# Routing the first token tile in the stage before, in a decoder step of 576 tokens on one core

### What is the reference?

```python
q = (xb @ w_query).reshape(tn, PEER_HEADS, 2, PK_HALF)
s = jnp.einsum('thkd,hknd->thkn', q, sub_keys).astype(jnp.float32)
top_s, top_i = lax.top_k(s, PK_TOPK)
cand_s = (top_s[:, :, 0, :, None] + top_s[:, :, 1, None, :]).reshape(tn, PEER_HEADS, PK_TOPK * PK_TOPK)
cand_i = (top_i[:, :, 0, :, None] * N_KEYS + top_i[:, :, 1, None, :]).reshape(tn, PEER_HEADS, PK_TOPK * PK_TOPK)
best_s, best_j = lax.top_k(cand_s, PK_TOPK)
experts = jnp.take_along_axis(cand_i, best_j, axis=-1)
gates = jax.nn.softmax(best_s, axis=-1).astype(xb.dtype)
act = jax.nn.gelu(jnp.einsum('thkd,td->thk', expert_u[experts], xb), approximate=False)
return jnp.einsum('thk,thkd->td', gates * act, expert_v[experts])
```

### What was edited?

In `front`, TensorE forms the scores of tile 0 between query products, ScalarE copies them, and VectorE routes the tile in 18 parts from the fifteenth query product on. Indices and gate values stand in two tensors (`ei0`, `gt0`) that `peer` reads. In `peer`, tile 0 has no scores and no routing. SyncE loads U's first tile and the activations, then tile 0's tokens, tile 4's queries, the keys, and only then U's second tile. GpSimd's first gather waits for the activations. Tile 4's scores come after four U tiles rather than eight. Three groups of semaphores of an earlier stage (`e_lf_in`, `e_k_in`, `e_v_in`) come from the pool that lives through the whole program. The diff, cut:

```diff
# front
+        ROUTE_AT = {14: (0,), 16: (1,), 17: (2,), 18: (3,), 19: (4,), 20: (5,), 21: (6,), 22: (7,), 23: (8,), 24: (9,), 25: (10,),
+                    26: (11,), 27: (12,), 28: (13, 14), 29: (15,), 30: (16,), 31: (17,)}
+                    if i == Q1 + RW - 1:
+                        sp.dma_start(sk[:, :, :], io["keysT"]).then_inc(sk_in, 16)
+                        sp.dma_start(iota[:, :], io["iota16"]).then_inc(sk_in, 16)
+                def scores(m):
+                    pe.wait_ge(q_out, m + 1)
...
+                    nc.tensor.matmul(acc[:, 4 + m // 4 % 2, m % 4 * NK:(m % 4 + 1) * NK], qo[:, m % 4, 0:P], sk[:, m, :],
+                                     start=True, stop=True).then_inc(scored, 1)
                         query(i)
+                        if 2 <= i - Q1 < NTL + 2:
+                            scores(i - Q1 - 2)
+                    for part in ROUTE_AT.get(i - Q1, ()):
+                        route(part)
# peer
-    SCORES_AT = {1: 1, 2: 4, 3: 7, 4: 11}
-    GATE_AT = {0: 1, 1: 3, 2: 6, 3: 10, 4: 14}
-    ROUTE_AT = {0: 1, 11: 2, 21: 3, 33: 4}
-    GATES_AT = {6: 0, 8: 1, 19: 2, 30: 3, 43: 4}
+    SCORES_AT = {1: 0, 2: 4, 3: 7, 4: 11}
+    GATE_AT = {0: 0, 1: 3, 2: 6, 3: 10, 4: 14}
+    ROUTE_AT = {1: 1, 11: 2, 21: 3, 33: 4}
+    GATES_AT = {0: 0, 8: 1, 19: 2, 30: 3, 43: 4}
             def _(sp):
-                for half in range(2):
-                    ks = slice(8 * half, 8 * half + 8)
-                    sp.dma_start(qt[:, ks, :], dr["qT"][ks, :, 0:P].rearrange("k p n -> p k n")).then_inc(q_first[half], 16)
-                    sp.dma_start(sk[:, ks, :], io["keysT"][:, ks, :]).then_inc(q_first[half], 16)
                 for e in range(2):
                     sp.dma_start(ut[:, e, :], io["u_tiles"][e].rearrange("p k n -> p (k n)")).then_inc(ut_in[e], 16)
                     if e == 0:
                         for q in range(4):
...
+                        sp.dma_start(x1[:, 0, :], dr["x1"][0:P, :]).then_inc(x1_in[0], 16)
+                        sp.dma_start(qt[:, :, 0:TS], dr["qT"][:, :, TP:T].rearrange("k p n -> p k n")).then_inc(q_in, 16)
+                        sp.dma_start(sk[:, :, :], io["keysT"]).then_inc(sk_in, 16)
                 sp.dma_start(iota[:, :], io["iota16"]).then_inc(const_in, 16)
                 sp.dma_start(tcol[:, :], io["tcol"]).then_inc(const_in, 16)
-                sp.dma_start(x1[:, 0, :], dr["x1"][0:P, :]).then_inc(x1_in[0], 16)
...
-                keys(1)
                 for half in range(2):
                     sp.dma_start(x1[half * TS:half * TS + TS, 1, :], dr["x1"][TP:T, :]).then_inc(x1_in[1], 16)
-                tiles(0, SCORES_AT[1] + 1)
                 keys(2)
-                tiles(SCORES_AT[1] + 1, SCORES_AT[2] + 1)
+                tiles(0, SCORES_AT[2] + 1)
-                scores(0)
...
+                dense(0, 4)
+                scores(1)
+                dense(4, 8 * SCORES_AT[2])
...
-                for part in range(6):
-                    route(0, part)
                 residual(0, 16)
                 tl.clear_last(pool)
-                pool.wait_ge(routed, 1)
+                for q in range(4):
+                    pool.wait_ge(xT_in[q], 16)
                 for k in range(PICKS):
-                    gather(k, io["expert_u"], ei[:, 0, k:k + 1])
+                    gather(k, io["expert_u"], ei0[:, k:k + 1])
```

More of the change, by code:

```diff
@@ L821, in mamba_and_samples @@
         v_new_in = tl.sem("e_v_new_in")
-        lf_in = tl.sem("e_lf_in")
-        k_in = [tl.sem(f"e_k_in{s}") for s in range(RK)]
-        v_in = [tl.sem(f"e_v_in{s}") for s in range(RV)]
+        lf_in = tl.pool_sem("e_lf_in")
+        k_in = [tl.pool_sem(f"e_k_in{s}") for s in range(RK)]
+        v_in = [tl.pool_sem(f"e_v_in{s}") for s in range(RV)]
         q_out = tl.sem("e_q_out")
@@ L1364, in _, with front @@
                         new_scores(g + 1)
-def front(nc, tl, io, dr):
+def front(nc, tl, io, dr, ei0, gt0):
     NTL = D // P
@@ L1387, in front @@
         xa, = over(("f_xa", [P, KA, T]))
-        qo, = over(("f_qo", [P, 4, NX1]))
+        qo, sk, s1, tv, ti, tf, bv, bi, ba, bf, ex, ef, iota = over(
+            ("f_qo", [P, 4, NX1]), ("f_sk", [P, 2 * PH, NK]), ("f_s1", [P, 2 * PH, NK]), ("f_tv", [P, 2 * PH, TOPK]),
+            ("f_ti", [P, 2 * PH, TOPK], U32), ("f_tf", [P, 2 * PH, TOPK]), ("f_bv", [P, PH, TOPK]), ("f_bi", [P, PH, TOPK], U32),
+            ("f_ba", [P, PH, TOPK], U32), ("f_bf", [P, PH, TOPK]), ("f_ex", [P, 2, PICKS]), ("f_ef", [P, PICKS]), ("f_iota", [P, TOPK]))
         mixH, = over(("f_mixH", [P, KT, T], F32R))
@@ L1442, in front @@
         q_out = tl.sem("f_q_out")
+        sk_in = tl.sem("f_sk_in")
+        scored = tl.sem("f_scored")
+        s_copied = tl.sem("f_s_copied")
         q_stored = [tl.pool_sem(f"f_q_stored{k}") for k in range(4)]
@@ L1578, in query @@
                     last.then_inc(item_done, 1)
+                def scores(m):
+                    pe.wait_ge(q_out, m + 1)
+                    if m == 0:
+                        pe.wait_ge(sk_in, 32)
+                    if m == 8:
+                        pe.wait_ge(s_copied, 1)
+                    nc.tensor.matmul(acc[:, 4 + m // 4 % 2, m % 4 * NK:(m % 4 + 1) * NK], qo[:, m % 4, 0:P], sk[:, m, :],
+                                     start=True, stop=True).then_inc(scored, 1)
                 for i in range(ITEMS):
@@ L1661, in copy_query, with copy_scores @@
                         act.wait_ge(q_stored[m % 4], 16 * (m // 4))
+                        act.wait_ge(scored, min(m - 3, NTL))
                     nc.scalar.copy(qo[:, m % 4, 0:hi - lo], acc[:, m % 4, 0:hi - lo]).then_inc(q_out, 1)
+                def copy_scores(half):
+                    act.wait_ge(scored, 8 * half + 8)
+                    nc.scalar.copy(s1[:, 8 * half:8 * half + 8, :].rearrange("p a b -> p (a b)"),
+                                   acc[:, 4:6, :].rearrange("p a n -> p (a n)")).then_inc(s_copied, 1)
                 split_xa(0)
@@ L1672, in _ @@
                         split(i + 1)
+                    if i in (Q1 + 10, Q1 + 18):
+                        copy_scores((i - Q1 - 10) // 8)
                     if i < M2:
@@ L1798, in x1_lo, with route, best8, where8 @@
                                     ALU.subtract).then_inc(x1_split, 1)
+                def route(part):
+                    four = [P, PH, TOPK, TOPK]
+                    eq = s1[:, :, :].rearrange("p (h k) (a b) -> p h (k a) b", k=2, b=TOPK)
+                    narrow = lambda i: s1[:, i, :]
+                    wide = lambda i: s1[:, 2 * i:2 * i + 2, :].rearrange("p a b -> p (a b)")
+                    def best8(src, lo, hi, vals, at):
+                        for i in range(lo, hi):
+                            v.max(vals[:, i, at:at + 8], src(i))
+                        dve.drain()
+                    def where8(src, lo, hi, vals, idx, at):
+                        for i in range(lo, hi):
+                            v.max_index(idx[:, i, at:at + 8], vals[:, i, at:at + 8], src(i))
+                        dve.drain()
+                    def strike8(src, lo, hi, vals):
+                        for i in range(lo, hi):
+                            v.match_replace(src(i), vals[:, i, 0:8], src(i), LOW)
+                        dve.drain()
+                    if part in (0, 3):
+                        half = part // 3
+                        dve.wait_ge(s_copied, half + 1)
+                        best8(narrow, 8 * half, 8 * half + 8, tv, 0)
+                        where8(narrow, 8 * half, 8 * half + 8, tv, ti, 0)
+                    if part in (1, 4):
+                        half = part // 4
+                        strike8(narrow, 8 * half, 8 * half + 8, tv)
+                        best8(narrow, 8 * half, 8 * half + 8, tv, 8)
+                    if part in (2, 5):
+                        half = part // 5
+                        where8(narrow, 8 * half, 8 * half + 8, tv, ti, 8)
+                    if part == 5:
+                        v.tensor_copy(tf[:, :, :], ti[:, :, :])
+                    if part == 6:
+                        halved = tv[:, :, :].rearrange("p (h k) a -> p h k a", k=2)
+                        v.tensor_tensor(eq, halved[:, :, 0, :].unsqueeze(3).to_broadcast(four),
+                                        halved[:, :, 1, :].unsqueeze(2).to_broadcast(four), ALU.add)
+                        dve.drain()
+                    if part == 7:
+                        best8(wide, 0, 4, bv, 0)
+                        where8(wide, 0, 4, bv, bi, 0)
+                    if part == 8:
+                        strike8(wide, 0, 4, bv)
+                        best8(wide, 0, 4, bv, 8)
+                    if part == 9:
+                        where8(wide, 0, 4, bv, bi, 8)
+                        best8(wide, 4, 8, bv, 0)
+                    if part == 10:
+                        where8(wide, 4, 8, bv, bi, 0)
+                        strike8(wide, 4, 8, bv)
+                    if part == 11:
```

(75 more changed lines are left out.)

### What did one profiled run look like?

One profiled execution on the slowest core, in us unless ns is written; L12 is line 12 of the kernel. 1 busy time (PEld: TensorE's weight loads), 2 busy tenths in 40 slices (PEclk: granted clock), 3 DMA queues, 4 the chain that ended last, 5 costly groups with the idle time before them and its releaser, 6 DMA issues. The chain is left out here.

```text
span 5258.6 us, 61057 instructions
## 1 busy us (share of the span) xinstructions
PE 3984.0 (76%) x24165; PEld 3204.5 (61%) x24165; DVE 3327.4 (63%) x4454; ACT 933.3 (18%) x1274; POOL 1476.5 (28%) x1641
## 2 busy tenths in 40 slices
PE   8999999999968887999998999999999700000000
PEld 7999999999955666997896555555555400000000
DVE  2323333343336666334445977879788799999998
ACT  2222232232222233223341000000000000000000
POOL 0000000000044441000010222222222377777774
PEclk9999999999978888999999999999999855555555
DMA  4332332333269996326566999999999999999998
GB/s 158 115 129 96 104 111 96 109 101 104 80 235 353 346 356 248 110 102 219 165 222 222 418 421 418 396 418 421 421 420 421 394 403 410 409 410 410 409 410 330
DMA packets 339992, 1462.12 MB, mean 278 GB/s; under 512 B 87268, under 2 KB 116356, under 8 KB 199928
## 3 DMA queue, kind: packets, MB, share of 16 engines
q0 software_dynamic: 175328, 995.65, 46.9%
q1 hardware_dynamic: 133608, 430.42, 22.9%
q10 hardware_dynamic: 30768, 32.11, 1.8%
HBM read 1362.71 MB, written 94.75 MB: 277 GB/s over the span
## 5 line engine op out<-in xcount | busy, mean ns | idle before, releaser
L2242 DVE SCALAR_TENSOR_TENSOR i_acc<-i_row,i_cf,i_acc 128x2048 f32<-128x2048 f32 x571 | 1344.8, 2355 | 156.7 <-DMA i_row<-in_expert_v,i_ei 120.4
L2049 PE MATMUL i_p_h<-i_xT,i_ut 128*128 128x384 f32 x4096 | 1322.0, 486 | 0.0
L2049 PEld LDWEIGHTS i_p_h<-i_xT,i_ut 128*128 128x128 f32 x4096 | 778.8, 190 | 540.8 <-DMA i_xT<-tmp_x1T 0.3
L2358 POOL DMA_INDIRECT i_row<-in_expert_v,i_ei x576 | 545.9, 948 | 635.5 <-DVE i_acc L2242 511.2
L265 PE MATMUL a_acc<-a_xh,a_wh 128*128 128x288 f32 x3104 | 672.4, 298 | 18.5 <-DVE a_xl L491 13.4
L265 PE MATMUL a_acc<-a_xh,a_wl 128*128 128x288 f32 x3104 | 665.6, 296 | 0.0
L265 PE MATMUL a_acc<-a_xl,a_wh 128*128 128x288 f32 x3104 | 665.0, 296 | 0.0
L265 PEld LDWEIGHTS a_acc<-a_xh,a_wh 128*128 128x128 f32 x3104 | 499.7, 189 | 30.0 <-issue 27.8
L2233 DVE CUSTOM_DVE_ANT_0 i_row<-i_row,i_acc 128x2048 f32<-128x2048 f32 x192 | 433.7, 2286 | 126.0 <-DMA i_row<-in_expert_u,i_ei 124.1
L265 PEld LDWEIGHTS a_acc<-a_xl,a_wh 128*128 128x128 f32 x3104 | 500.8, 189 | 0.0
L265 PEld LDWEIGHTS a_acc<-a_xh,a_wl 128*128 128x128 f32 x3104 | 500.8, 189 | 0.0
(11 more groups left out here) (314 smaller groups left out, 5337.8 us busy)
## 6 DMA issues: line engine op xcount, KB each, us to landing
i_ut<-in_u_tiles SPq DMA_DIRECT2D x128, 1024.0 KB, 9.6
a_w<-in_w_in SPq DMA_DIRECT2D x97, 1024.0 KB, 4.9
f_w<-in_w_out SPq DMA_DIRECT2D x32, 1024.0 KB, 5.1
f_w<-in_w_query SPq DMA_DIRECT2D x32, 1024.0 KB, 5.2
tmp_Ha<-i_ho ACTq DMA_DIRECT2D x128, 192.0 KB, 9.2
tmp_uT<-a_out POOLq DMA_DIRECT2D x65, 288.0 KB, 2.4
f_w<-in_w_bs SPq DMA_DIRECT2D x16, 1024.0 KB, 4.8
tmp_xcT<-f_cv POOLq DMA_DIRECT2D x32, 288.0 KB, 4.3
```

The lines of the kernel that those rows point to most:

```text
L2049: last = nc.tensor.matmul(p_h[:, e % 2, 0:ND], ut[:, e % RU, k * P:(k + 1) * P], xT[:, k, :], start=(k == 0), stop=(k == KT - 1))
L2242: v.scalar_tensor_tensor(acc, row[:, m % R, :], cf[:, j, k:k + 1], acc, ALU.mult, ALU.add).then_inc(row_used, 1)
L2358: pool.indirect_dma_start(row[:, m % R, :], None, table, bass.IndirectOffsetOnAxis(index, axis=0)).then_inc(row_in[m % R], 16)
```

### What were the times without the change?

| what | us |
|---|---|
| median of three runs | 5277.45 |
| lowest and highest | 5275.3, 5281.16 |
| the profiled execution's own time | 5260.49 |
| its span | 5258.6 |
| PE, DVE, POOL busy in the span | 3984.0, 3327.4, 1476.5 |
| query products, 2700 to 2750 us: PE, DVE busy | 50.00, 16.75 |
| experts, 3000 to 3200 us: PE, DVE busy; DMA moved | 198.84, 153.71; 421 GB/s |
| experts, 4400 to 4600 us: PE, DVE busy; DMA moved | 0.00, 188.10; 410 GB/s |

### What was predicted before the run?

DMA was taken to bound the experts' stage from its gathers, with TensorE busy throughout the U products; TensorE's 45 to 50 us loss moves picks from 4184.86 to about 4230, so 5277 + 43 = 5320 us, 8 times in 10 between 5276 and 5342.

### What happened to the run time?

New time over old: 1.0058, so slower.

The kernel became slower by about 0.6%: 5305.85 us median of five runs (5301.59 to 5323.67) against 5277.45 us (5274.31 to 5282.21). The ratio is 1.0058, 95% interval 1.0039 to 1.0076, or 21 to 40 us. The profiled execution took 5307.1 us, its span is 5305.4 us.

What follows compares the result with a forecast made beforehand.

Steps and rivals of the forecast that it cites:

- The last step of the sum: End of the kernel: the end moves with the picks, from 4184.86 to about 4230, giving 5277 + 43 = 5320 us.
- the 4 us of score matmuls: Query products: 16 score matmuls for tile 0 add some 4 us to TensorE.
- The reading that DMA moves 403 to 421 GB/s from 3000 us to the end: Experts' stage: DMA moves 403 to 421 GB/s, so the stage lives from the start of its gathers.
- the routing hides in the query products: Query products: VectorE had 33 of 50 us free beside them, so tile 0's routing hides there.
- earlier gathers only wait at the end of the U products: End of U products: gathers coming 30 us earlier only wait there, unless the products end earlier too.
- TensorE loses 45 to 50 us waiting for U's second tile, behind tile 4's queries: Start of U products: U's second tile lands near 2890 rather than the due 2841; TensorE loses about 45 to 50 us.
- the forecast's own counter-case: Start of U products: small pieces slip through before gathers fill the queues, TensorE keeps pace; end 7 to 12 us earlier, about 5268.
- The forecast's price for 2,048 small pieces among gathers: SyncE's queue: tile 4's queries, 16 x 128 pieces of 256 bytes, take 45 to 50 us; an earlier such load took 49.3.

### Why was the prediction right, and where its steps were not?

**The outcome and its cause.** The kernel became 28 us slower at the median (ratio 1.0058, 1.0039 to 1.0076). The main cause: tile 1's queries, 1 MB in 2,048 pieces of 512 bytes, now stand in SyncE's queue ahead of the refill of the U ring (the six buffers that feed TensorE's products with U), while the early gathers already fill the DMA engines. The load took 44.2 us, and TensorE waited 28.5 us for U's seventh tile, the first of the refill. The products end later by that, and GpSimd may read their results (its "picks") only after the last of them is stored. Each of three runs took away one condition, and the long wait was gone in each:

- Long pieces: with as many bytes in 128 pieces of 8 KB at that place (the keys; tile 1's own queries are left out) the load took 9.1 us and the kernel 5279.01 us, ratio 1.0020.
- The place: with the refill ahead of the query load the kernel took 5283.32 us, ratio 1.0019.
- Running gathers: with the gathers held until the query load was issued, it landed in 6.0 us and the kernel took 5280.03 us, ratio 1.0016.

A second wait, of 12.0 us for U's second tile, is smaller. It was 3.0 us with the refill first and the gathers held until the ring was full, and the picks then started 31.3 + 7.6 us earlier in the stage than in the changed kernel: 31.3 with the order alone, 7.6 more with the gathers held.

**The forecast** was 5320 us, slower, range 5276 to 5342. Time and direction hold; the forecast's loss of 43 us was half as large again as the measured 28, and lies above its interval of 21 to 40. The last step of the sum is loose: its own positions move the picks from 4184.86 to 4230, which is 45 us, and the 4 us of score matmuls are not in it. The reading that DMA moves 403 to 421 GB/s from 3000 us to the end is not quite so either: from 4200 to 4400 us it was 392, in the last 58 us 232. Nothing in the sum goes by it.

**That the routing hides in the query products: right.** The time from the first to the last copied query product went from 204.1 to 207.7 us; 3.6 us is near the 4 forecast for the 16 score matmuls.

**That earlier gathers only wait at the end of the U products: right.** GpSimd stood 53.3 us at the last store of their results. The run in which the gathers waited only for a full U ring shows it without the starving: they started 30 us earlier in the stage than before, GpSimd waited 21.4 us for the store, and the time was 0.9999 (0.9989 to 1.0010) of before. The early routing by itself gains nothing here, since the U products set when the picks may start: 1356 us into the stage in both kernels.

**That TensorE loses 45 to 50 us waiting for U's second tile, behind tile 4's queries: wrong in its place.** Those queries were issued at 2832.5 us and the first gather at 2841.0. They landed in 12.4 us, not 45 to 50, and in 12.5 us where no gather ran beside them: the small pieces slipped through, as the forecast's own counter-case had it. That case held only in part, since TensorE did not keep its pace: it lost 12.0 us there. With the gathers held back it was 3.0 to 3.5 us, so most of it came from the early gathers beside the keys and U's second tile, which are long pieces. The forecast's price for 2,048 small pieces among gathers was right, but for another load: the change also moved tile 1's queries ahead of the refill, a line of the diff that the forecast passed over, and they took 44.2 us. Together the waits are 40.5 us, near the 45 to 50, by two errors that cancel; that nearness is luck.

**What the sum left out.** TensorE's clock was low after each of its waits: 0.53 granted from 2834 to 2838 us, behind the wait of 14.5 us at the start of the stage, 0.54 from 2858 to 2862, and 0.50 ahead of U's seventh tile. The tile behind each wait took 12.5, 12.2 and 13.0 us to its copy rather than 10.3 (the first tile before: 10.6), and the U products' busy time grew from 1322.0 to 1328.4 us. "TensorE: Matmul & The Clock Gate" in the Trainium skill, part 1, has the clock gated by how busy TensorE was, with 1.2 and 2.4 GHz as its two states; the rows at 0.50 and 1.00 agree. On the other side the products began 7.3 us after the start of the stage rather than 14.1, without tile 0's scores ahead of them. So 40.5 + 6.4 - 6.9 = 40.0 us for the last product; its copy moved by 39.7. The picks moved by 36.3, since before they began 12.5 us after the last copy and now 9.2.

**The rest of the difference.** The shift of the picks and the 3.6 us ahead of the stage make 36.3 + 3.6 = 39.9 us, the upper end of the interval. The same sum for the five other runs, against the measured ratio in us:

| the changed kernel, with | sum, us | measured, us |
|---|---|---|
| the refill first | 8.6 | 10 |
| that, and tile 4's queries and the keys behind U's first six tiles | 25.0 | 24 |
| the gathers held until tile 4's scores are formed | 9.1 | 8 |
| the refill first, the gathers held until the ring is full | 1.0 | -1 |
| long pieces at the place of tile 1's queries | 8.6 | 11 |

The two profiled executions, before and after, differ by 46.8 us of span, and 6.7 us of that lie ahead of the first query product (its copy is at 2605.0 before, 2611.7 after), where the change touches only where three groups of semaphores are taken from. In the five other runs, which all have the change there, that copy lies at 2611.7 to 2618.1. Of the kernel before there is one trace, and that execution was 17 us under its own median. The sums leave those 6.7 us out and still meet the five medians within 3 us, which speaks for chance of single executions; no run isolates it.

### What carries over to other kernels?

When a change makes one stream of transfers start earlier, look at every load that now runs beside it: a load of many small pieces can take several times as long there (here 44.2 us rather than 6.0), and all loads behind it in its queue wait with it. Put refills of a ring that feeds an engine ahead of such loads, or let the small load go before the stream starts. And before a strand is pulled forward, find the next place where it meets another one: a lead that ends in a wait there is worth only the difference of the two ends.

### What did the runs show of the hardware?

- The same 1 MB load of 2,048 pieces of 512 bytes landed in 6.0 us when it was issued just ahead of the first gather, and in 44.2 to 51.4 us among running gathers of rows of 8 KB; half as many bytes in as many pieces took 70.0 us there, and 1 MB in 128 pieces of 8 KB took 9.1.
- Over 56 us two queues sent 2,679 and 2,283 packets, but 19.47 and 2.58 MB: they came out near level in packets, not in bytes.
- Small pieces also hold up the engine that issues them: behind 2,048 pieces of 256 bytes SyncE stood 43.88 us at the issue of the next load among gathers, and 9.42 us with no gather running. Later loads were not even issued in that time. That the queue was full then is likely, but no run shows it.
